# A mixture-of-experts layer: the order of the experts, the moment of one weight split, and the words that steer each block

## What was changed

The routing gives each expert a key (its number of blocks, then its number), ranks the keys, and places the 16 of highest rank at even places and the others at odd places of a new order, with expert 0 kept first; blocks, weight loads and row slots follow that order. The numbers of the experts in that order stand in `blk`, and the queue that loads weights reads one of them for each expert. The four tables of words become one word for each block: the place of the expert that ended, times 16, plus four flags; engines take them apart in registers. Behind a larger expert, piece 5 is now split at the start of the step and not late in it.

```diff
+        spread = R4[:, 1100:1100 + NE].bitcast(I32)
...
+                    for b in range(4):
+                        nc.gpsimd.iota(spread[:, EG * b:EG * b + EG], pattern=[[4, 2], [8, 2], [16, 2]],
+                                       base=b // 2 + 2 * (b % 2), channel_multiplier=0).then_inc(s_tri, 1)
...
+            link(nc.vector.memset(rt_wc[:, 0:NE - 2], 6.0))
+            link(nc.vector.memset(rt_wc[:, NE - 2:NE], 2.0))
+            link(nc.vector.tensor_copy(rt_R, spread))
+            link(ts(rt_kb, iof[:, 0:NE], -1.0, float(NE - 1), ALU.mult, ALU.add))
+            link(ts(rt_kb[:, 0:1], rt_kb[:, 0:1], 4096.0, None, ALU.add))
...
             link(ts(rt_nb, rt_ci, 1.0, None, ALU.max))
+            link(stt(out=rt_key, in0=rt_nb, scalar=float(NE), in1=rt_kb, op0=ALU.mult, op1=ALU.add))
+            link(tt(out=rt_kd, in0=rt_kn, in1=ident[:, 0:NE].unsqueeze(1).broadcast_to([P, 2, NE]), op=ALU.mult))
+            link(red(rt_kc, rt_kd, AX.X, ALU.add))
+            link(ts(rt_gt, rt_key, rt_kc[:, 1:2], None, ALU.is_gt))
+            link(red(rt_rk, rt_gt, AX.X, ALU.add))
+            link(ts(rt_pos, rt_R, rt_rk, None, ALU.is_equal))
+            link(ts(rt_po[:, 0, :], rt_pos, rt_kc[:, 0:1], None, ALU.mult))
+            link(ts(rt_po[:, 1, :], rt_pos, pf, None, ALU.mult))
+            dve.sem_inc(s_or, 1)
             link(nc.vector.memset(rt_one, 1.0))
-            link(nc.vector.tensor_tensor_scan(rt_be, rt_one, rt_nb, 0.0, ALU.mult, ALU.add))
-            link(tt(out=rt_bs, in0=rt_be, in1=rt_nb, op=ALU.subtract))
+            dve.wait_ge(s_on, 1)
+            link(nc.vector.tensor_copy(rt_on.rearrange("p v e -> p (v e)"), AX2[1][:, P:P + 2 * NE]))
+            link(nc.vector.tensor_tensor_scan(rt_be, rt_one, rt_nbo, 0.0, ALU.mult, ALU.add))
+            link(tt(out=rt_bs, in0=rt_be, in1=rt_nbo, op=ALU.subtract))
+            link(tt(out=rt_gt, in0=rt_pos, in1=rt_bs, op=ALU.mult))
+            link(red(rt_rk, rt_gt, AX.X, ALU.add))
+            link(ts(rt_dg, ident[:, 0:NE], rt_rk, None, ALU.mult))
+            dve.sem_inc(s_or, 1)
+            be = rt_be
+            link(ts(rt_mu, rt_nbo, 1.5, None, ALU.is_ge))
...
+            link(red(rt_eb, rt_bk[:, 0:NE - 1], AX.X, ALU.add))
+            link(nc.vector.tensor_copy(blk[:, NBT + 1:NBT + 1 + NE], rt_ord[0:1, :]))
+            dve.wait_ge(s_on, 2)
+            link(nc.vector.tensor_copy(rt_bs, AX2[1][:, 2 * P:2 * P + NE]))
...
-            be = rt_be
-            link(ts(rt_bk, be, pf, None, ALU.is_le))
...
-            link(red(rt_eb[:, 3:4], rt_bk[:, 0:NE - 1], AX.X, ALU.add))
...
+            pe.wait_ge(s_or, 1)
+            nc.tensor.matmul(AX2[1][:, P:P + 2 * NE], ones[0:NE, :], rt_po[0:NE].rearrange("p v e -> p (v e)"),
+                             start=True, stop=True).then_inc(s_on, 1)
+            pe.wait_ge(s_or, 2)
+            nc.tensor.matmul(AX2[1][:, 2 * P:2 * P + NE], ones[0:NE, :], rt_dg[0:NE, :], start=True, stop=True).then_inc(s_on, 1)
...
-            for v in range(WORDS):
-                last = nc.tensor.matmul(AX2[0][0:1, P * v:P * v + P], rt_eb[:, v:v + 1], ident[:, :], start=True, stop=True)
-            last.then_inc(s_tb, 1)
+            nc.tensor.matmul(AX2[0][0:1, 0:P], rt_eb, ident[:, :], start=True, stop=True).then_inc(s_tb, 1)
...
+        ended = lambda w: w // 16
+        expert = lambda w: w // 16 + (w % 4 + 1) // 2
+        behind_several = lambda w: w % 2 > 0
+        behind_single = lambda w: w % 4 > 1
+        frees = lambda w: w % 8 > 3
+        ends_several = lambda w: w % 16 > 7
...
             with sp.Fori(0, NE - 1) as i:
+                e = word(sp, i + (NBT + 2), NE - 1)
                 for j in range(NPC):
                     sp.wait_ge(s_pL, NPC * i + (NPC + j + 1 - RAW))
-                    region.load_piece(sp, weights, i + 1, j)
+                    region.load_piece(sp, weights, e, j)
...
             def step(g, j, peeled):
-                e = word(act, g, NE - 1)
-                multi = word(act, 3 * NBT + g, 1)
+                w = word(act, g, 16 * NE - 1)
+                e = expert(w)
                 if not peeled:
-                    new = word(act, NBT + g - 1, 1)
-                    single = new - word(act, 3 * NBT + g - 1, 1)
-                    freed = word(act, 2 * NBT + g - 1, 1)
-                    with act.If(single > 0):
+                    with act.If(behind_single(w)):
                         high(e, 2)
                         act.nop()
+                    with act.If(behind_several(w)):
+                        high(e, 5)
+                        act.nop()
                 rows_high(g + 1, 1 - j, 0, not peeled)
...
-                    with act.If(new > 0):
+                    with act.If(behind_single(w)):
                         high(e, 5)
                         act.nop()
-                    with act.If(multi > 0):
+                    with act.If(ends_several(w)):
                         high(e + 1, 4)
                         act.nop()
-                    before = word(act, g - 1, NE - 1)
-                    with act.If(freed > 0):
+                    with act.If(frees(w)):
                         act.wait_ge(s_2a, g)
-                        high(before + 2, 0)
+                        high(e + 1, 0)
                         act.nop()
                     copy_y(g - 1, 1 - j)
...
```

More of the change, by code:

```diff
@@ L30 @@
 NB = SLOTS // P
-WORDS = 4
 NBT = NB + 4
@@ L148, in build_mixer @@
         rt_M1, rt_M2, rt_M, rt_P, rt_S = rv(NT, NE), rv(NT, NE), rv(NT, NE), rv(NT, NE), rv(NT, NE)
-        rt_tot, rt_nb, rt_one, rt_be, rt_bs = rv(NE), rv(NE), rv(NE), rv(NE), rv(NE)
+        rt_tot, rt_one, rt_be, rt_bs = rv(NE), rv(NE), rv(NE), rv(NE)
         rt_ci = rv(NE).bitcast(I32)
@@ L154, in build_mixer @@
         rt_bk = rv(NE)
-        rt_eb = rv(4)
-        rt_mu = rv(NE)
+        rt_eb = rv(1)
+        rt_mu, rt_w1, rt_wc = rv(NE), rv(NE), rv(NE)
+        rt_kn, rt_kd, rt_on, rt_po = rv(2, NE), rv(2, NE), rv(2, NE), rv(2, NE)
+        rt_kb, rt_gt, rt_pos, rt_dg, rt_R = rv(NE), rv(NE), rv(NE), rv(NE), rv(NE)
+        rt_kc = rv(2)
+        rt_rk = rv(1)
+        rt_nb, rt_key, rt_nbo, rt_ord = rt_kn[:, 0, :], rt_kn[:, 1, :], rt_on[:, 0, :], rt_on[:, 1, :]
         rt_b1 = rv(1)
@@ L243, in build_mixer @@
         s_rk = sem("ranks_ready")
+        s_or = sem("expert_keys_sorted")
+        s_on = sem("expert_order_ready")
         s_tri = sem("routing_constants")
@@ L833, in _ @@
             dve.wait_ge(s_lc, NT)
-            dve.wait_ge(s_tri, 6)
+            dve.wait_ge(s_tri, 10)
             dve.wait_ge(s_zt, NT)
@@ new lines, in _ @@
+            link(nc.vector.tensor_tensor_scan(rt_be, rt_one, rt_nbo, 0.0, ALU.mult, ALU.add))
[6 more added lines that the diff above has]
+            link(ts(rt_mu, rt_nbo, 1.5, None, ALU.is_ge))
+            link(tt(out=rt_wc, in0=rt_wc, in1=rt_mu, op=ALU.subtract))
@@ new lines, in _ @@
+            link(stt(out=rt_bk, in0=be, scalar=pf, in1=rt_wc, op0=ALU.is_equal, op1=ALU.mult))
+            link(ts(rt_mu, rt_mu, 8.0, None, ALU.mult))
+            link(stt(out=rt_w1, in0=be, scalar=rt_b1, in1=rt_mu, op0=ALU.is_equal, op1=ALU.mult))
+            link(tt(out=rt_bk, in0=rt_bk, in1=rt_w1, op=ALU.add))
+            link(ts(rt_w1, be, pf, 16.0, ALU.is_lt, ALU.mult))
+            link(tt(out=rt_bk, in0=rt_bk, in1=rt_w1, op=ALU.add))
+            link(red(rt_eb, rt_bk[:, 0:NE - 1], AX.X, ALU.add))
@@ L914, in _ @@
                    op=ALU.is_equal).then_inc(s_oh, 1)
-            be = rt_be
-            link(ts(rt_bk, be, pf, None, ALU.is_le))
[L918 to L924, removed]
-            link(red(rt_eb[:, 3:4], rt_bk[:, 0:NE - 1], AX.X, ALU.add))
             dve.sem_inc(s_rt, 1)
-            link(nc.vector.tensor_scalar(blk[:, WORDS * NBT:WORDS * NBT + 1], be[0:1, NE - 1:NE], 1.0, None, ALU.subtract))
+            link(nc.vector.tensor_scalar(blk[:, NBT:NBT + 1], be[0:1, NE - 1:NE], 1.0, None, ALU.subtract))
             dve.wait_ge(s_tb, 2)
-            link(nc.vector.tensor_copy(blk[:, 0:WORDS * NBT].rearrange("o (v b) -> o v b", v=WORDS),
-                                       AX2[0][0:1, 0:WORDS * P].rearrange("o (v b) -> o v b", v=WORDS)[:, :, 0:NBT]))
+            link(nc.vector.tensor_copy(blk[:, 0:NBT],
+                                       AX2[0][0:1, 0:NBT]))
             link(stt(out=free, in0=AX2[1][:, 0:NBT], scalar=0.5, in1=zf, op0=ALU.is_lt, op1=ALU.mult))
@@ L1154, in _ @@
             pe.wait_ge(s_rt, 4)
-            pe.wait_ge(s_tri, 6)
+            pe.wait_ge(s_tri, 10)
             pe.wait_ge(s_lc, NT)
@@ L1303, in build_experts @@
         word = lambda eng, j, hi: eng.value_load(blk[0:1, bass.ds(j, 1)], min_val=0, max_val=hi)
-        last_block = lambda eng: eng.value_load(blk[0:1, WORDS * NBT:WORDS * NBT + 1], min_val=0, max_val=NB - 1)
+        ended = lambda w: w // 16
[4 more added lines that the diff above has]
+        ends_several = lambda w: w % 16 > 7
```

(46 more changed lines are left out.)

## The computation

```python
def hier_moe(h, w_group, w_expert, w1, w3, w2):       # n = 2048, D = 1024, FF = 512
    ...                                               # gates, expert_id: 2 experts of one group for each token
    order = jnp.argsort(expert_id)
    counts = jnp.bincount(expert_id, length=N_EXPERTS)
    padded = ((counts + ROW_BLOCK - 1) // ROW_BLOCK) * ROW_BLOCK
    pad_end = jnp.cumsum(padded)
    ...
    def expert_block(args):
        xb, e = args                                  # 128 rows and their expert
        return (jax.nn.silu(xb @ w1[e]) * (xb @ w3[e])) @ w2[e]
    yr = lax.map(expert_block, (xr, blk_e)).reshape(cap, d)
    out = jnp.zeros((n, d), f32).at[row_token].add(yr.astype(f32) * row_gate[:, None])
```

## The kernel as it stood

| | before |
|---|---|
| time, median of 3 | 2108.22 us |
| the profiled execution: its time, its span | 2105.44 us, 2103.5 us |
| mean granted TensorE clock | 0.932 |
| PE busy | 1768.0 us (84%) |
| DVE busy | 1103.1 us (52%) |
| ACT busy | 716.2 us (34%) |
| read from and written to HBM | 308.99 MB, 64.23 MB |
| 989 to 1064 us (routing): PE, DVE busy | 25.28, 49.96 us |
| 1600 to 1700 us (all larger experts): PE busy, DMA | 99.07 us, 228 GB/s |
| 1300 to 1400 us (mostly single-block experts): PE busy, DMA | 85.64 us, 314 GB/s |

### Profiler output for the unedited kernel

How to read it: one execution, slowest core, us unless ns; L and a number is a source line. 1 busy time by engine, 2 the same in 40 slices (tenths; PEclk the granted TensorE clock), 3 DMA queues, 4 the chain that set the end, 5 groups by cost and what they waited for, 6 DMA issues and landing times. The chain is left out here.

```text
span 2103.5 us, 29595 instructions
## 1 busy us (share of the span) xinstructions
PE 1768.0 (84%) x7610; PEld 1212.9 (58%) x7611; DVE 1103.1 (52%) x1432; ACT 716.2 (34%) x804; POOL 322.7 (15%) x405
## 2 busy tenths in 40 slices
PE   6985998889999799998178998899999999988810
PEld 3444545745444645554156886678888877767610
DVE  5933884245655001111836647766446576577638
ACT  3331322311111111111135536554435465466502
POOL 2100110000000000000312222223222222212115
PEclk9997999999999899998579999999999999999955
DMA  8127303530111511012248768977546677789787
GB/s 241 30 80 156 100 24 121 194 146 30 60 61 38 183 40 60 31 60 77 83 157 306 266 231 296 322 252 255 212 179 239 239 271 258 267 314 321 272 319 321
DMA packets 152373, 373.97 MB, mean 178 GB/s; under 512 B 20864, under 2 KB 29136, under 8 KB 151280
## 3 DMA queue, kind: packets, MB, share of 16 engines
q1 hardware_dynamic: 136000, 314.38, 43.4%
q0 software_dynamic: 13872, 49.97, 6.4%
q10 hardware_dynamic: 2448, 8.91, 1.0%
HBM read 308.99 MB, written 64.23 MB: 177 GB/s over the span
## 5 line engine op out<-in xcount | busy, mean ns | idle before, releaser
L1469 DVE TENSOR_TENSOR split<-raw,split 128x2048 f32 (+1 forms) x188 | 430.3, 2290 | 155.1 <-ACT split L1376 138.2
L1104 PE MATMUL UP<-arena 128*128 128x512 f32 x1024 | 447.6, 595 | 8.2 <-issue 7.0
L1376 ACT ACTIVATE split<-raw 128x2048 f32 (+1 forms) x188 | 359.8, 1915 | 195.3 <-DMA raw<-in_moe_w 94.8
L1577 PE MATMUL H<-split,xH 128*128 x736 | 304.9, 414 | 62.3 <-DVE split L1469 60.6
L1104 PEld LDWEIGHTS UP<-arena 128*128 128x128 f32 x1024 | 193.0, 191 | 239.8 <-issue 238.4
L1579 PE MATMUL H<-split,xL 128*128 x736 | 295.1, 401 | 0.0
L1578 PE MATMUL H<-split,xH 128*128 x736 | 293.9, 399 | 0.0
L955 PE MATMUL UP<-arena 128*128 128x512 f32 x512 | 224.1, 596 | 0.0
L1577 PEld LDWEIGHTS H<-split,xH 128*128 128x128 f32 x736 | 142.1, 193 | 99.9 <-issue 73.1
L805 DVE SCALAR_TENSOR_TENSOR arena<-arena,UP 128x512 f32<-128x512 f32 x32 | 22.0, 688 | 323.8 <-ACT arena L527 322.1
L955 PEld LDWEIGHTS UP<-arena 128*128 128x128 f32 x512 | 96.9, 192 | 116.4 <-issue 116.4
(11 more groups left out here) (248 smaller groups left out, 1949.5 us busy)
## 6 DMA issues: line engine op xcount, KB each, us to landing
raw<-in_moe_w SPq DMA_DIRECT2D x384, 512.0 KB, 4.7
arena<-in_x SPq DMA_DIRECT2D x32, 512.0 KB, 4.3
arena<-y_d SPq DMA_DIRECT2D x32, 512.0 KB, 18.7
arena<-W_d SPq DMA_DIRECT2D x16, 512.0 KB, 3.3
arena<-in_ssm_w_out SPq DMA_DIRECT2D x2, 4096.0 KB, 13.4
arena<-T_d SPq DMA_DIRECT2D x16, 512.0 KB, 3.7
arena<-G_d SPq DMA_DIRECT2D x32, 256.0 KB, 4.1
h_d<-arena SPq DMA_DIRECT2D x16, 512.0 KB, 2.9
```

Source lines behind the costliest of these rows:

```text
L1104: last = nc.tensor.matmul(UP[nh][:, BK * vg:BK * vg + BK], hT[i % 2][:, P * k:P * k + P], w[:, D * vg + BK * nh:D * vg + BK * nh + BK], st ...
L1376: nc.scalar.activation(out, raw[j % RAW][:, :], ACT.Copy).then_inc(s_pH, 1)
L1469: sub = lambda out, a, h: nc.vector.tensor_tensor(out=out, in0=a, in1=h.bitcast(F32), op=ALU.subtract)
L1577: nc.tensor.matmul(out, aH, wH[:, at], start=start, stop=False)
```

## Measured

Faster: a run takes 1.8% less time than it did.

The changed kernel takes 2074.09 us, the median of four (2070.7 to 2082.6), against 2109.78 us (2108.18 to 2115.53) of the kernel before beside it. The ratio is 0.9821, with a 95% interval of 0.9801 to 0.9842.

A forecast was written before the change was run, and what follows sets the result against it. The prediction took TensorE to bound steps of or after larger experts, and weight loads to bind 18 steps behind singles at 23 us. Terms -39 - 4 + 7 = -36 us gave 2072 us, in 8 of 10 cases 2050 to 2093.

The forecast's parts named there:

- the order and the early split: Expert steps: 13 of 18 load-bound steps each 3 us shorter, as an earlier-freed raw buffer lets weights load sooner; 39 us.
- the packed words: Start of expert steps: one word for five starts the first split some 2 us earlier; 4 us over the other 27.
- a wait for weights would in part hide this: Steps behind a single: the first split's some 2 us earlier start in part hides under the wait for weight loads.
- the raw buffer of piece 5 free some 14 us sooner: Behind a larger expert: early split frees this buffer, so the next expert's piece 2 loads while the queue is little used.
- The claim that bytes bind the steps with six splits: Expert stage: DMA bytes are unchanged, and 18 steps behind singles stay bound by their own loads at 23 us.
- The routing: Ahead of the experts: small instructions, two TensorE round trips and moved table instructions, less three table products, add 7 us.
- The round trips to TensorE: In the routing: two added trips taken at 2 us each, against 4.1 us of the longer existing one.

## Review

### Why the prediction was right in its sum and wrong in its terms

The forecast was 2072 us, from 2050 to 2093, and 36 us less than before; measured were 2074.09 us and 35.7 us less. That the sum came out so well was luck: the forecast gave the order and the early split some 25 us too much and the packed words some 19 us too little. The parts of the sum, where a step is one block of 128 rows, and a step behind an expert with a single block has six splits of weights to do, most others three:

**The main cause is the packed words.** The forecast gave the new order and the early split 3 us on each of 13 steps behind a single expert, 39 us, and saw in the words only a help there and 4 us elsewhere. That is the step that failed, by crediting the wrong part of the change. With the old order and the late split and only the words packed, the stage of the experts went from 903.0 to 879.6 us: 23.4 of the 37.7 us that it gained. With five word loads a step put back on ScalarE and VectorE, their values unused, it rose to 908.0 us and the kernel to 2114.2 us, 1.0039 times the kernel before; one put back on TensorE moved the stage by 2.3 us. What the order and the early split would give with the words unpacked, no run shows.

**Where the words cost.** The forecast had read the right row, 3.37 us of idle time with nothing waited for ahead of the first split, and had named it as word loads. In a step behind a single that no load holds up, the first split follows silu by 3.98 us before and by 1.69 us in the changed kernel. That is 2.3 us for four loads fewer, or 0.57 us each. The page "DMA: Bandwidth & Descriptors" of the Trainium skill, under latency and other measured facts, gives about 0.6 us as the floor of a `tensor_load`, the instruction that these words compile to; by that, the trace agrees. That a wait for weights would in part hide this was right for the steps with six splits: with the words alone packed, their first split waited for its load in 16 of 17 cases, against 3 of 17 before, and their mean fell only from 23.11 to 22.67 us. The gain that the forecast missed lies in the other 28 steps, whose mean fell from 18.22 to 17.65 us. The four of them that follow a step with six splits fell from 18.9 to 16.5 us, which is 9.8 us; with the unused loads put back they took 19.4 us. So with fewer loads in line they make up more of a late silu. The other 24 gave 6 us. In all that is 28 x 0.57 + 17 x 0.44 = 23.4 us. Five loads in 45 steps are, at 0.57 us, some 128 us of each engine's time by this estimate; putting them back cost 28.4 us, so most of them still lie under other waits.

**The order and the early split** were priced at 39 us and gave 14.3 us of the stage, the first of them alone 2.9 us and the second alone 2.3 us; by the medians of the kernels they gave 17.4 us. The forecast expected the steps with six splits to shorten by 3 us. They did not: 22.67 us without the pair, 22.83 us with it. The steps after them did, so the forecast had the wrong place too. Where a step with six splits waits for its last load, silu is late but TensorE has gone on to the next block; if the next step splits only three pieces or none, it catches up. Such steps take 16.1 us on average in the changed kernel. Before, 3 of the 17 steps with six splits had such a neighbour; in the new order 13 have. So the mean of the 28 others fell from 17.65 to 17.04 us, which is 17 us, and the steps with six splits gave 3 us back. With the new order and the late split the same neighbours gave 14 us, but the steps with six splits rose to 23.33 us and took 11 us of it. The forecast had the raw buffer of piece 5 free some 14 us sooner. In one such step, compared with and without the early split, the next load into it was issued 7.9 us sooner; the first split then no longer waited for its load (3 of 17 steps, against 16 of 17), but later pieces of the same step still did, 3.33 us at the last one.

**The claim that bytes bind the steps with six splits** was right. With half the bytes of each weight load they fell from 22.8 to 18.6 us and the kernel to 2027 us. In a run of three single-block experts the core moved 328 GB/s with its DMA engines 94% busy. The Trainium skill, "DMA: Bandwidth & Descriptors", section on specifications, puts the limit of HBM for each core at about 358 GB/s, the half of a stack that two cores share; the window lies 8% below that. This kernel runs on one core alone, and no run here shows what limit holds for it. Nor do the 201 MB of weights bind the stage as a whole: it moved 274 GB/s on average, and with half the bytes it took 817.5 us, 47.7 us less. Whether another order could win part of that was not tried.

**Idle and busy time.** Of the 37.7 us, TensorE's idle time gave 27.3 us and its busy time 10.4 us: the same 3780 products took 832.3 us before and 821.8 us after, at a mean granted clock of 0.98 and 0.99. With the words alone packed they took 827.1 us, and with the unused loads put back 832.1 us. The forecast had no term for this.

**The routing** was priced at 7 us and costs 6.2 us (66.2 to 72.4 us). The round trips to TensorE were taken at 2 us each, after a longer one of 4.1 us. They were 0.64 us of waiting and none: the two large products of the longer one, with 512 columns each, take most of its time (1039.74 to 1043.31 us in the trace after), and a small one takes 0.68 us. The rest is 19 more instructions on VectorE, whose busy time rose from 48.3 to 52.1 us, a wait for the table that is 0.9 us longer, and gaps between instructions.

**The other terms.** The way from the table to the first silu got shorter by 1.7 us (28.8 to 27.1) and that from the last silu to the end by 2.4 us (108.7 to 106.3). In all, 37.7 + 1.7 + 2.4 - 6.2 = 35.6 us, close to what the medians differ by. In the two profiled executions the spans differ by 27.8 us only, since the mixer, ahead of all this, ended 7.8 us later in the second: the first conversion of the routing starts at 996.90 us before and at 1004.68 us after. In the six profiles of the experiments, all with the new routing, it starts at 1001.2 to 1004.7 us. With one profile of the kernel before, it stays open whether the change costs something ahead of the routing, and the close match of the sum and the medians may be chance in part.

### What to carry to other kernels

Count the loads of words into registers on an engine that must answer another within a few microseconds: at 0.57 us each here they stood in its line like work, on every step, and idle time that ends at "issue" ahead of a step's first instruction is where they showed. Bits of one word, taken apart in registers, replaced several loads here. Where steps bound by loads and steps bound by products are mixed, look at what follows each slow step, since a light neighbour gives part of its delay back. Give the order and the moment at which a buffer is freed one test each and one together: 2.9 and 2.3 us of the stage apart, which single profiles hardly resolve, were 14.3 us as a pair.

### What the runs showed of the hardware that was not expected

Five unused word loads a step on ScalarE and on VectorE moved the stage of the experts by 28.4 us, one a step on TensorE by 2.3 us, which one profile each hardly resolves. VectorE waited 0.64 us for TensorE over one product with 64 columns, and 4.20 us over three products, two of them with 512 columns, that filled 4.0 us of it. The same 3780 products of the stage took from 811.8 us (with half the bytes loaded, where TensorE was idle for 5.8 us of the stage) to 832.3 us (before, idle for 70.7 us), with mean granted clocks of 1.00 and 0.98.
